# Output projections: the memory parts of the last two pairs at full token width

### What does this kernel compute?

```python
# two layers (i = 0: gated linear attention, i = 1: Conformer convolution), x is 512 tokens x 1024
x = layer_norm(ALPHA * x + 0.5 * swiglu(x, ffn1_w_gu[i], ffn1_w_down[i]), ln_g[i, 0], ln_b[i, 0])
if i % N_MIXERS == 0:
    y, qm = gla_mix(x @ gla_w_in[j], ...)
    w_out = gla_w_out[j]
else:
    y, qm = conv_mix(x @ conv_w_in[j], ...)
    w_out = conv_w_out[j]
m = mem_attention(qm, mem, mem_w_kv[i])
x = layer_norm(ALPHA * x + jnp.concatenate([y, m], axis=-1) @ w_out, ln_g[i, 1], ln_b[i, 1])
x = layer_norm(ALPHA * x + 0.5 * swiglu(x, ffn2_w_gu[i], ffn2_w_down[i]), ln_g[i, 2], ln_b[i, 2])
```

### What does the change do?

For d = 4 to 7 the memory part is computed for all 512 tokens in the turn of h = 0. Its matmuls are 512 columns wide (helper `mm3_whole`) and not 256 (`mm3_half`), 48 of them per layer in place of 96. The turn of h = 1 holds main parts alone. The main parts, the waits and the signals stay.

```diff
                         def memory_part(t):
                             for k in range(A_K):
-                                mm3_half(h, bank[OUT_BANKS[2][h][2 * p + t]], spare[:, 0, A_K * p:A_K * p + A_K],
-                                         spare[:, 1, A_K * p:A_K * p + A_K], k, t, mo_hi, mo_lo, k, h == 0 and k == 0, False)
+                                mm3_whole(bank[OUT_BANKS[2][h][2 * p + t]], spare[:, 0, A_K * p:A_K * p + A_K],
+                                          spare[:, 1, A_K * p:A_K * p + A_K], k, t, mo_hi, mo_lo, k, k == 0)
 
                         if h == 0:
                             pe.wait_ge(lo_ready, n0 + 5 + p)
@@
                             pe.wait_ge(y_half, half_no(ln, 0, 5 + 2 * p) + 1)
                         for t in range(2):
                             to = bank[OUT_BANKS[2][h][2 * p + t]]
-                            if h:
-                                memory_part(t)
                             for k in range(B_K):
                                 last = mm3_half(h, to, whi[:, p], wlo[:, p], k, t, y_h, y_l, k, False, k == B_K - 1)
```

### What does the profiler show before the change?

How to read it: one execution, slowest core, us unless ns; L and a number is a source line. 1 busy time by engine, 2 the same in 40 slices (tenths; PEclk the granted TensorE clock), 3 DMA queues, 4 the chain that set the end, 5 groups by cost and what they waited for, 6 DMA issues and landing times.

```text
span 2037.4 us, 34031 instructions
## 1 busy us (share of the span) xinstructions
PE 2019.5 (99%) x13317; PEld 1846.8 (91%) x13317; DVE 1349.9 (66%) x1843; ACT 810.8 (40%) x1165; POOL 820.6 (40%) x576
## 2 busy tenths in 40 slices
PE   9999999999999999999999999999999999999998
PEld 9899998888988999999889999989887799999887
DVE  4477774553335678777456888746899986777645
ACT  5433352263433254445225444423353434434422
POOL 1588830044413457881005888101100435887000
PEclk9999999999999999999999999999999999999999
DMA  7533333332201234543332444323644232332232
GB/s 252 207 124 124 124 129 104 99 106 63 83 32 63 94 103 145 168 148 112 99 113 93 151 159 156 107 94 109 185 126 175 83 98 90 103 103 93 89 102 90
DMA packets 229512, 239.11 MB, mean 117 GB/s; under 512 B 5999, under 2 KB 222189, under 8 KB 227628
## 3 DMA queue, kind: packets, MB, share of 16 engines
q1 hardware_dynamic: 228780, 235.68, 35.4%
q10 hardware_dynamic: 640, 2.16, 0.3%
HBM read 215.80 MB, written 22.02 MB: 117 GB/s over the span
## 4 chain that ended last, share of the span: by engine, by line
PE 89%; DVE 3%; POOL 3%; ACT 2%; issue 2%; DMA 1%; DVEq 0%; SPq 0%; ACTq 0%; POOLq 0%
PE bank L1841 12%; PE bank L1842 12%; PE bank L1843 12%; PE bank L1977 11%; PE bank L1979 11%; PE bank L1978 11%; PE bank L1852 3%; PE bank L1853 3%; PE bank L1854 3%; PE bank L1931 1%; DVE wlo L1175 1%; ACT whi L710 1%; PE bank L1936 1%; PE bank L2301 1%; PE bank L2300 1%
## 5 line engine op out<-in xcount | busy, mean ns | idle before, releaser
L710 ACT CAST whi<-raw 128x2048 fp32r<-128x2048 f32 (+3 forms) x190 | 322.3, 1697 | 873.6 <-POOL scratch L592 433.8
L1175 DVE TENSOR_TENSOR wlo<-raw,whi 128x2048 fp32r<-128x2048 f32 (+2 forms) x164 | 353.7, 2157 | 232.8 <-ACT whi L710 232.6
L569 POOL TENSOR_TENSOR tiny<-tiny 128x2 f32<-128x2 f32 (+1 forms) x13 | 9.4, 725 | 566.0 <-DVE tiny L1455 566.0
L532 POOL TENSOR_TENSOR wlo<-raw,whi 128x256 fp32r<-128x256 f32 x128 | 99.9, 815 | 309.6 <-DVE wlo L1175 168.4
L588 POOL TENSOR_TENSOR raw<-raw 128x512 f32<-128x512 f32 x72 | 223.2, 3099 | 0.0
L1841 PE MATMUL bank<-h_hi,whi 128*128 128x512 f32 x528 | 207.1, 392 | 0.0
L1842 PE MATMUL bank<-h_lo,whi 128*128 128x512 f32 x528 | 205.5, 389 | 0.0
L1843 PE MATMUL bank<-h_hi,wlo 128*128 128x512 f32 x528 | 205.5, 389 | 0.0
L592 POOL TENSOR_TENSOR scratch<-raw,s 128x512 f32<-128x512 f32 x72 | 152.8, 2123 | 46.2 <-DVE ex_lo L1182 46.2
L1977 PE MATMUL bank<-t_hi,whi 128*128 128x256 f32 x576 | 163.4, 284 | 1.8 <-DVE bank L1242 1.8
L1977 PE MATMUL bank<-t_hi,ex_hi 128*128 128x256 f32 x576 | 163.6, 284 | 1.0 <-DVE bank L1234 0.6
(11 more groups left out here) (368 smaller groups left out, 5820.9 us busy)
## 6 DMA issues: line engine op xcount, KB each, us to landing
raw<-in_ffn_w_gu_dram SPq DMA_DIRECT2D x88, 1024.0 KB, 4.9
raw<-in_ffn_w_down_dram SPq DMA_DIRECT2D x32, 896.0 KB, 4.4
raw<-in_ffn_w_down_dram SPq DMA_DIRECT2D x32, 512.0 KB, 3.4
raw<-in_gla_w_in_dram SPq DMA_DIRECT2D x14, 1024.0 KB, 5.1
early_raw<-in_conv_w_in_dram SPq DMA_DIRECT2D x18, 512.0 KB, 4.2
lo_scratch<-early_lo SPq DMA_DIRECT2D x18, 512.0 KB, 3.2
diag_scratch<-diag_tmp SPq DMA_DIRECT2D x8, 1024.0 KB, 7.9
raw<-in_conv_w_in_dram SPq DMA_DIRECT2D x16, 512.0 KB, 5.0
```

The source lines that it names most:

```text
L532: last = nc.gpsimd.tensor_tensor(to[:, k, :], whole[:, k, :], high[:, k, :].bitcast(F32), ALU.subtract)
L710: nc.scalar.copy(whi[:, s, 0:kc, 0:width], raw[:, s, 0:kc, 0:width]).then_inc(hi_ready, 1)
L1175: nc.vector.tensor_tensor(wlo[:, s, 0:kc, 0:width], raw[:, s, 0:kc, 0:width], whi[:, s, 0:kc, 0:width].bitcast(F32), ALU.subtract).then_in ...
```

### How fast was the old version?

| what | value |
|---|---|
| median of three runs | 2034.96 us (2034.17 to 2035.77) |
| profiled execution, its own time | 2039.36 us |
| span of the profile | 2037.4 us |
| TensorE (PE) matmuls | 2019.5 us, 99% of the span, 13317 matmuls |
| VectorE (DVE) | 1349.9 us, 66% |
| ScalarE (ACT) | 810.8 us, 40% |
| PE's share of the chain that ended last | 89% |
| TensorE clock granted, mean | 0.995 |
| DMA | 117 GB/s over the span |

### Faster or slower?

New time over old: 1.0018, so close to no change.

The changed kernel took 2040.39 us, the median of 18 runs, against 2036.66 us, the median of 18 runs of the kernel before: the ratio is 1.0018, 95% interval 1.0011 to 1.0025. So it is slower by 3.7 us. Two of the 18 runs, at 4971.30 and 7476.44 us, lie far from the others (2038.25 to 2044.10 us) and are left out of the ratio; what they waited for is unknown. Without them the median is 2040.19 us, 3.5 us above the kernel before. The kernel before is not as steady as its first three runs looked: its 18 runs lie between 2034.17 and 2041.15 us.

A forecast was written before the change was run, and what follows sets the result against it. TensorE was taken to bound the kernel nearly everywhere, except a TensorE-VectorE relay ending the output projection. Delays of 0.4 to 0.8 us and 1.2 to 1.6 us summed to about 2 us more: 2036.8 us, range 2033.6 to 2038.6.

The forecast's parts named there:

- the spread of 1/std comes later: End of the output projection: TensorE spreads the first half's 1/std later by 0.8 us in the first layer, 1.6 us in the second.
- the wait for the second pair is covered: Longer first turn covers TensorE's wait for VectorE before the second pair: 1.41 us in the first layer, about 0.63 us in the second.
- VectorE waits for that spread: VectorE, already idle 1.11 us for the spread, moves its norm and queue by the same amount, up to the second half's squares.
- Where TensorE meets VectorE: TensorE, done with the second turn some 2 us sooner, waits at the second half's sums; the saving turns into a wait.
- 0.4 us of slack: Second half's squares on VectorE ended at 719.43 us, 0.4 us before TensorE began their sums at 719.86 us.
- The sum: End moves by about 0.4 to 0.8 us in the first layer and 1.2 to 1.6 us in the second: about 2 us more.
- The outcome held likeliest: Whole kernel: time within 0.2% of before, chance 92%; faster by over 0.2% had 2%, slower 6%.
- A gain of 3.3 us for a relay with slack: If the TensorE-VectorE relay at the output projection's end had slack: 1.2 + 1.41 + 0.63 = 3.3 us saved, 2031.7 us.
- The doubled loss: Strongest way to a clear loss: late release of weight buffers also delays the next FFN's splits, about 2039.5 us; slower had 6%.

### Why was the prediction partly right and missed the range?

*That the spread of 1/std comes later.* Right, and to the size. 0.8 and 1.6 us were forecast from the cadence of the matmuls; the spread came 0.78 and 1.56 us later after the first memory matmul than before.

*That the wait for the second pair is covered.* Right: its idle of 1.26 us in the first layer is gone.

*That VectorE waits for that spread, so that its norm and all that is queued behind it move by the same amount.* Right in kind: VectorE's queue carries the delay to TensorE. But in the changed kernel the hand-over that holds VectorE is the one before, that of the sums. They came 2.22 us later in the first layer (25.30 against 23.08 us after the first memory matmul) and 3.00 us in the second. VectorE was idle 2.28 us for them and then no more for the spread. Its norm started 1.03 and 1.82 us later and not 0.78 and 1.56 us; that the next FFN was late by nearly the same as the spread is partly luck. The main cause of the loss is that the first turn now does the memory part of d = 6 and 7 for both halves, ahead of the sums and the spread that VectorE's norm of the first half waits for. With that one part put back in halves, and d = 4 and 5 left wide, the kernel took 2032.87 us beside 2036.44 us of the kernel before, ratio 0.9981 (0.9972 to 0.9990): the memory part of d = 4 and 5 stood ahead of the spread anyway, so that moving it forward only fills TensorE's wait. With the new order but 256-column matmuls it took 2042.23 us, ratio 1.0027 (1.0017 to 1.0037), so the loss belongs to the order.

*Where TensorE meets VectorE.* Wrong place. The prediction put the new wait at the sums of the second half, with 0.4 us of slack, and so allowed 0.4 to 0.8 us in the first layer and 1.2 to 1.6 us in the second. TensorE stopped earlier, at the first matmul of the next FFN, for a step of VectorE that is queued behind the same norm, the split that makes the low part of that FFN's first weights. Already in the kernel before that split ended at 716.32 us and the matmul started at 716.46 us: there was no slack, and the prediction had no term for this place. The FFN started 0.83 and 1.53 us later after the first memory matmul, the whole delay. With 2.75 us of matmuls whose results are not used put into the wait the FFN began no later (38.54 us against 38.59 us after the first memory matmul), and with the split moved ahead on VectorE it began at 37.09 us. So the idle, which the profile puts down to issue, was the wait for that split.

*The sum.* The prediction's sum of about 2 us was mis-sized; from the first memory matmul to the spread of the second half the traces give 2.12 + 1.56 = 3.68 us, and the medians 3.7 us. Without the 0.4 us of slack the prediction's own terms make 0.8 + 1.6 = 2.4 us. The term that is missing is the clock, which the prediction put at nothing. In the first layer the granted clock was 0.65 in the stretch that follows the new idle of 2.77 us, and that stretch took 4.92 us in place of 3.40 us, 1.52 us more, of which 1.3 us were still there at the next spread (2.12 - 0.83). With those unused matmuls in the wait the clock stayed at 1.00, and the loss by the traces was 0.86 + 1.57 = 2.43 us, with the median 1.7 us above before: about what the prediction had summed up without the clock. The other runs point the same way: the mean granted clock was 0.9962 over 16 runs of the changed kernel, 0.9973 over 33 runs of the kernel before and 0.9972 over the 12 with the wait filled. Over a span of 2037 us the 0.0011 between the first two are about 2.2 us, an estimate, so on average the clock may cost more than the 1.3 us of the one trace; its exact share of the loss stays open.

*The range.* The range, 2033.6 to 2038.6 us, was laid around 2034.96 us, the median of three runs that differed by only 1.6 us. The median of 18 runs of the same kernel is 2036.66 us, with single runs up to 2041.15 us, so the starting point was 1.7 us too low. Moved up by that, the range would have ended at 2040.3 us, 0.1 us below the median that was measured. The outcome held likeliest, within 0.2%, fits the ratio of 1.0018, but its interval reaches past 1.002. A gain of 3.3 us for a relay with slack did not come about in the changed kernel. The doubled loss, 2039.5 us, was near in size, but late weight buffers were not its cause: VectorE began the first split right behind the step ahead of it, and the second after an idle of 0.40 us for ScalarE, in before 0.39 us.

### What carries over to other kernels?

Where two engines hand work to each other, merging work into its first user can delay the hand-over by more than it saves: here 1.24 us saved by wider matmuls in the two layers stood against an order that alone, with the fall of the clock behind it, cost 5.8 us. Ask for each piece that is pulled forward whether it stands ahead of a result that another engine waits for, and pull forward only what stands ahead of that result anyway, into a wait that is already there. When, as here, a consumer starts 0.14 us after its producer's end, count it as having no slack, and look at everything in the producer's queue, not only at the step in mind.

### What did the runs show of the hardware that was not expected?

An idle of 2.77 us on TensorE was followed by half clock. In the changed kernel the 256-column matmuls went from a start every 0.12 us to one every 0.21 us, which is 256 columns at 1.2 GHz, 0.9 us behind the idle; after one of 2.68 us in the same trace the clock stayed at 1.00. In the kernel with the new order at 256 columns the clock fell after both idles, 2.77 and 2.67 us. It did not fall in the stretch where the idle was filled, nor where it was split into 1.27, 0.45 and 0.29 us. Over all their runs the two kernels with the long idles had mean clocks of 0.9962 and 0.9960, and the kernel before and the three others 0.9972 to 0.9976. The Trainium skill, "TensorE: Matmul & The Clock Gate", section "Part 1: The HAM clock gate", says that the throttled state is the default, that activity lifts it, and that the same kernel meets it differently from run to run. The trace agrees that it varies, here within one execution: nearly the same idle was followed by 4.92 us for the stretch in one layer and 3.42 us in the other. What decides between the two was not tried here.

Half clock also came without an idle ahead of it, before either program reached the change. In both traces it came behind 32 matmuls of one column each, which the profile shows as 4.68 us (before) and 3.63 us (after) of busy TensorE: the matmuls of 512 columns that follow start 0.43 us apart, and the clock is 0.83 and 0.91 between 620 and 640 us. Between 400 and 470 us it was 0.95 in one trace and 1.00 in the other. In the main this put the two traces 4.19 us apart in a part that both programs share, more than the change is worth.
